# A hybrid decoder step with expert lookup on one core: a quarter of one tile's row sums moved to TensorE, that sum put ahead of the last tile's dots, and a weight chunk loaded later

## The chip, the core and the metric

The kernel runs on one core of a Trainium2 chip. The metric is device time in microseconds: 2613.91 us as the median of three runs (2613.0 to 2615.32). One more execution was profiled; all rows below are from that one.

## The reference, cut to what matters

The step takes 256 prompt tokens and 64 sample tokens (8 sequences of 8), each 2048 wide, through one decoder layer. The first half is an adaptive norm, an input projection, attention in three branches, a pooling mixer and an output projection. The change touches the second half, an expert lookup, and the adaptive gate that multiplies its result:

```python
def adaln(c, w_ada, b_ada):
    m = jax.nn.silu(c) @ w_ada + b_ada
    return m.reshape(c.shape[0], 6, D_MODEL)
...
    q = (xb @ peer_wq).reshape(PEER_TBLOCK, PEER_HEADS, 2, PEER_QDIM // 2)
    s = jnp.einsum('thpd,phkd->thpk', q, peer_subkeys, ...)
    s1, i1 = lax.top_k(s[:, :, 0], PEER_TOPK)
    s2, i2 = lax.top_k(s[:, :, 1], PEER_TOPK)
    ...                                  # top 16 of the 256 sums; eid: 16 experts a head
    g = jax.nn.softmax(sc, axis=-1)
    a = jax.nn.gelu(jnp.einsum('td,thkd->thk', xb, peer_u[eid], ...), approximate=False)
    return jnp.einsum('thk,thkd->td', (g * a), peer_v[eid])
...
y_prompt = x1 + mod_p[:, 5] * peer(h2, ...)
```

Each token so needs 8 x 16 = 128 rows of `peer_u` (dots with the token's state) and then the same 128 rows of `peer_v` (a weighted sum). A row is 2048 floats, 8 KB.

## The kernel before, in words

Tokens lie on the 128 partitions. Tile 0 and tile 1 are the prompt's two halves; tile 2 holds the 64 sample tokens twice, each copy doing 64 of their 128 rows. A "row" below is one gather: an indirect DMA that brings for each of the 128 tokens its own expert's 8 KB, 1 MB in all, from HBM into one buffer.

**Phases.** The gathers run in six phases, u for dots and v for sums: u0, v0 (128 rows each, tile 0), u1 (128, tile 1), u2 (64, tile 2), v1 (128, tile 1), v2 (64). The list is `PHASES`. The first three (`N_INLINE`) are unrolled and use a ring of six buffers; the last three are hardware loops over eight buffers with copied indices (`idxs`).

**Who does what.** GpSimd issues one indirect DMA per row, in order (L649 unrolled, L660 in the loops), each after the buffer's former row has been used: VectorE counts `s_rowfree` up by one per row. VectorE does a dot as one fused multiply-and-reduce (L1935 and L1972) and a sum as one multiply-add into `acc` (L1949 and L1975). Before each phase of sums ScalarE applies gelu to the dots (L798) and VectorE multiplies them by the softmax shares and clears `acc` (`weights`, L1919 and L1922).

**Work beside the rows.** After each unrolled row VectorE takes one step of a generator. Beside u0 that is the second half of tile 0's routing and the attention of tile 1; beside v0 the attention of the samples, the output projection and the first half of tile 1's routing; beside u1 `finish(0)` (tile 0's gate and residual, L1926 and L1927) and three halves of routing: `experts(1,1)`, `experts(2,0)`, `experts(2,1)`. One half of routing is a chain of searches for the 16 largest (L1701, L1706, L1712) and one-hot selections (L1743 to L1747), cut into 22 steps and ended by L1749. `experts(1,0)`, which gives the indices of the first rows of u1, starts beside v0 but mostly runs behind it.

**Weights.** SyncE loads weights in pieces of about 1 MB in the order of the list `pieces`, each when the slot it goes to is free; TensorE uses them in the same order and counts `s_free`. The sixth chunk of `w_ada` (16 pieces, `("ada", 5, c)`, L416, used in L945), from which the gate behind the experts is made, stands between tile 0's query weights (L422) and the input weights of tiles 1 and 2 (`ia`, L418, used in L1249 and L1252; `ib`, L420, used in L1260 to L1265). ScalarE copies the chunk (`chunk_out(5)`, L671), then takes the exponents of tile 0's routing (`expert_exp(0)`, L794, one instruction per half), then copies what `ia` gave (L806 to L808); TensorE's `ib` waits for these copies. At row 100 of u0 GpSimd's queue also issues four small bias loads for chunk 5 (L615) and two large copies from DRAM to DRAM.

Of the kernel before, what the change touches and what calls it, by code (L numbers as in the profile page):

```python
# [14 lines left out]
D = 2048  # L15
# [33 lines left out]
N_INLINE = 3  # L49
# [80 lines left out]
def build(nc, I, O, scratch):  # L130
    ctx = ExitStack()
    with ctx:
# [127 lines left out]
        rows_ring = view(0, NROW, D)  # L260
        loop_row = [view(R_W + 4096, D), view(R_W + 6144, D)] + [rows_ring[:, (LOOP_ROW0 + i) % NROW, :] for i in range(NROW)]
# [75 lines left out]
        s_stage, s_dots, s_gelu = sem("dots_staged"), sem("dots_ready"), sem("gelu_ready")  # L337
        s_facc, s_fold, s_y = sem("acc_ready"), sem("folded"), sem("y_ready")
# [32 lines left out]
        pieces += [("ada", 5, c) for c in range(NK)]  # L371
# [1077 lines left out]
        def _(dve):  # L1449
# [453 lines left out]
            def beside_dots1():  # L1903
# [6 lines left out]
                for t in (1, 2):  # L1910
                    shares(t)
# [107 lines left out]
```

## Time and profile before

| what | value |
|---|---|
| median of three runs | 2613.91 us |
| the profiled execution, its span | 2618.39 us, 2616.5 us |
| VectorE busy | 1821.2 us (70%) |
| GpSimd busy | 1183.0 us (45%) |
| TensorE busy, mostly in the first half | 1091.9 us (42%) |
| DMA, mean over the span | 361 GB/s |

The page cuts the span into 40 slices of 65.4 us. The digit of a slice is the busy share of an engine in tenths, and the row in GB/s is what all DMA moved. Where that row stands at 422 it does not rise any further in any slice but for one or two units. Slices 10 to 16 are u0, 17 to 23 v0, 24 to 29 u1 and the rest u2, v1 and v2.

### The profile page before, as it was taken

The page shows a single profiled execution, that of the slowest core. Times are in us where ns is not written, and L with a number is a line of the kernel's source. Part 1 is how long each engine was busy: PE and PEld are TensorE (multiplying, and loading weights), DVE is VectorE, ACT ScalarE, POOL GpSimd, SP SyncE. Part 2 cuts the span into 40 slices and gives each one's busy share as a digit, 9 for nine tenths or more (in the row PEclk, how much of TensorE's full clock was granted, in tenths as well). Part 3 has the DMA queues.
Part 4 walks back from the last instruction along what each step waited for, and adds up shares of the span by engine and source line. Part 5 has one row for each costly group of instructions (what it writes and reads, how often), then busy time and mean ns, then how long its engine had stood idle before and what let it go on. Part 6 is the DMA issues. An engine that isn't in the chain of part 4 may idle for free.

```text
span 2616.5 us, 17809 instructions
## 1 busy us (share of the span) xinstructions
PE 1091.9 (42%) x6075; PEld 621.9 (24%) x6077; DVE 1821.2 (70%) x2250; ACT 213.3 (8%) x573; POOL 1183.0 (45%) x690
## 2 busy tenths in 40 slices
PE   5699998787980543256975940000000000000000
PEld 2363544472330422243332940000000000000000
DVE  1010122136768977997558579999999999999998
ACT  3110022100010221121001020000000000000000
POOL 1000100002228645575223303334888888888784
PEclk9799899898995555566995975555555555555555
DMA  9949899769999989999997929887999999999997
GB/s 302 332 186 423 321 422 233 240 265 421 422 422 405 377 365 345 408 410 364 344 387 315 417 117 365 309 306 291 422 422 422 422 422 422 422 422 422 422 422 285
DMA packets 163160, 944.46 MB, mean 361 GB/s; under 512 B 34759, under 2 KB 44559, under 8 KB 56950
## 3 DMA queue, kind: packets, MB, share of 16 engines
q0 software_dynamic: 94912, 682.66, 65.1%
q1 hardware_dynamic: 68167, 260.74, 27.7%
q8 instruction: 48, 0.79, 0.1%
q14 instruction: 33, 0.27, 0.0%
HBM read 937.36 MB, written 10.26 MB: 362 GB/s over the span
## 4 chain that ended last, share of the span: by engine, by line
DVE 33%; DMA 22%; PE 21%; POOL 12%; issue 9%; SPq 2%; ACT 1%; POOLq 0%; DVEq 0%
DVE arena L1975 13%; DMA arena<-in_peer_u,arena 11%; DVE arena L1935 9%; POOL arena L649 6%; DMA arena<-in_w_out 6%; POOL arena L660 5%; PE PS L1426 3%; PE PS L995 3%; DVE arena L1949 3%; DMA arena<-in_w_ada 2%; DMA arena<-in_peer_v,arena 2%; PE PS L945 2%; PE PS L1232 2%; PE PS L1049 2%; DVE arena L1706 1%
## 5 line engine op out<-in xcount | busy, mean ns | idle before, releaser
L1935 DVE CUSTOM_DVE_ANT_0 arena<-arena 128x2048 f32<-128x2048 f32 x256 | 582.2, 2287 | 120.0 <-DMA arena<-in_peer_u,arena 118.9
L649 POOL DMA_INDIRECT arena<-in_peer_u,arena x256 | 407.4, 1591 | 561.9 <-DVE arena L1935 368.6
L1975 DVE SCALAR_TENSOR_TENSOR arena<-arena 128x2048 f32<-128x2048 f32 x192 | 451.6, 2352 | 11.9 <-DVE arena L1965 1.9
L1444 PE MATMUL PS<-arena 128*64 128x512 f32 x8 | 5.9, 903 | 1059.7 <-DVEq L1987 1059.7
L660 POOL DMA_INDIRECT arena<-in_peer_v,arena x192 | 408.2, 2126 | 70.0 <-issue 57.6
L1949 DVE SCALAR_TENSOR_TENSOR arena<-arena 128x2048 f32<-128x2048 f32 x128 | 300.9, 2351 | 113.3 <-DMA arena<-in_peer_v,arena 110.5
L649 POOL DMA_INDIRECT arena<-in_peer_v,arena x128 | 200.5, 1566 | 271.2 <-DVE arena L1949 235.5
L1444 PEld LDWEIGHTS PS<-arena 128*64 128x64 f32 x8 | 1.6, 213 | 1063.9 <-issue 1063.9
L1972 DVE CUSTOM_DVE_ANT_0 arena<-arena 128x2048 f32<-128x2048 f32 x64 | 146.2, 2292 | 11.4 <-DMA arena<-in_peer_u,arena 9.5
L660 POOL DMA_INDIRECT arena<-in_peer_u,arena x64 | 139.9, 2185 | 19.5 <-issue 19.5
L945 PE MATMUL PS<-arena 128*32 128x512 f32 x768 | 118.2, 715 | 64.4 <-DMA arena<-in_w_ada 61.0
L1404 PE MATMUL PS<-arena 128*128 128x512 f32 x256 | 123.7, 640 | 20.9 <-DMA arena<-in_w_out 20.4
L1701 DVE MAX8 arena<-arena 128x8 f32<-128x128 f32 (+1 forms) x144 | 37.4, 324 | 80.3 <-ACT arena L788 65.6
L1480 DVE COPY arena<-PS 128x120 f32<-128x120 f32 x4 | 0.9, 278 | 127.6 <-PE PS L995 127.6
L1426 PEld LDWEIGHTS PS<-arena 128*128 128x128 f32 x512 | 84.0, 191 | 0.4 <-issue 0.3
L1426 PE MATMUL PS<-arena 128*128 128x192 f32 x512 | 84.0, 327 | 0.0
L603 POOL DMA_DIRECT2D arena<-in_k_pool x1 | 0.8, 776 | 168.6 <-PE PS L995 168.6
L995 PE MATMUL PS<-arena 64*64 64x120 f32 (+1 forms) x1024 | 74.5, 307 | 0.0
L1404 PEld LDWEIGHTS PS<-arena 128*128 128x128 f32 x256 | 51.0, 204 | 94.2 <-issue 61.8
L928 ACT ACTIVATE arena<-arena 128x8 int32 x32 | 6.7, 210 | 762.6 <-DVE arena L1975 438.4
L995 PEld LDWEIGHTS PS<-arena 64*64 64x64 f32 x1024 | 61.6, 165 | 16.0 <-issue 5.0
L1260 PE MATMUL PS<-arena 128*128 128x512 f32 x128 | 60.9, 620 | 2.9 <-ACT arena L808 2.9
(343 smaller groups left out, 1737.4 us busy)
## 6 DMA issues: line engine op xcount, KB each, us to landing
arena<-in_w_ada SPq DMA_DIRECT2D x96, 1024.0 KB, 12.4
arena<-in_w_in SPq DMA_DIRECT2D x32, 1048.0 KB, 10.0
arena<-in_peer_wq SPq DMA_DIRECT2D x32, 1024.0 KB, 10.0
arena<-in_w_in SPq DMA_DIRECT2D x32, 768.0 KB, 12.3
arena<-in_w_out SPq DMA_DIRECT2D x16, 1024.0 KB, 36.6
arena<-in_w_out SPq DMA_DIRECT2D x32, 512.0 KB, 31.2
arena<-in_peer_u,arena POOLq DMA_INDIRECT x320, 11.5
arena<-in_peer_v,arena POOLq DMA_INDIRECT x320, 13.8
```

What stands on the lines that cost most here:

```text
L649: pool.indirect_dma_start(out=rows_ring[:, k % NROW, :], out_offset=None, in_=tables[kind], in_offset=bass.IndirectOffsetOnAxis(ap=ids[:, ...
L660: pool.indirect_dma_start(out=loop_row[s], out_offset=None, in_=tables[kind], in_offset=bass.IndirectOffsetOnAxis(ap=idxs[:, half, s:s + 1 ...
L945: last = mm(PS[32 * j:32 * j + 32, 6 if k in (0, 5) else 7, :], cT[:, c, :], w[:, j * SECTION:(j + 1) * SECTION], start=(c == 0), stop=(c ...
L995: last = mm(PS[h, bank, gp * 150:gp * 150 + n], WC[c][h, gp, l, :], src(h, 2 * c + gp, slice(l, l + step_to + 1, CMP_STRIDE)), start=(l == ...
L1049: mm(PS[:, n, :], hT0[:, c, :], w[:, n * 512:(n + 1) * 512], start=(c == 0), stop=(c == NK - 1))
L1260: mm(PS[:, 4 + n, :], x1_, w[:, o:o + 512], start=(c == 0), stop=(c == NK - 1))
L1404: last = mm(PS[:, 4 * h + 2 * k + m, :], OT12[:, c, k * 128:(k + 1) * 128], w[:, i, m * 512:(m + 1) * 512], start=(c == 0), stop=(c == NK ...
L1426: last = mm(PS[:, m // 2, (m % 2) * 192:(m % 2 + 1) * 192], w[:, m * 128:(m + 1) * 128], H2T_12[:, c, :], start=False, stop=(c == NK - 1 a ...
L1935: V.tensor_tensor_reduce(out=buf, in0=buf, in1=h2(t), scale=1.0, scalar=0.0, op0=ALU.mult, op1=ALU.add, accum_out=dots[:, t, r:r + 1]).the ...
L1949: V.scalar_tensor_tensor(out=acc[0], in0=rows_ring[:, k % NROW, :], scalar=dots[:, 0, r:r + 1], in1=acc[0], op0=ALU.mult, op1=ALU.add).the ...
L1972: V.tensor_tensor_reduce(out=buf, in0=buf, in1=h2(t), scale=1.0, scalar=0.0, op0=ALU.mult, op1=ALU.add, accum_out=stage_a[:, s:s + 1]).the ...
L1975: V.scalar_tensor_tensor(out=acc[t], in0=buf, scalar=stage_w[:, s:s + 1], in1=acc[t], op0=ALU.mult, op1=ALU.add).then_inc(s_rowfree, 1)
```

## The change

The phases become u0, v0, u1, v1, u2, v2, and the first four are unrolled. In v1 each fourth row (`PE_ROWS`: rows 3, 7, ... 119, thirty of 128) is summed on TensorE: two rows ahead VectorE writes a diagonal matrix of that row's weights (`diag`, two buffers), TensorE multiplies it with the row in four matmuls of 512 columns that add up in four PSUM banks over all thirty rows, and GpSimd's gather into that row's buffer waits for TensorE (`s_prow`). At the end VectorE adds the four banks to `acc[1]`. Tile 2's routing and `finish(0)` go from beside u1 to beside v1. Chunk 5 of `w_ada` is loaded behind the query weights of tiles 1 and 2, in three slots, and multiplied behind their scores; its bias loads go from GpSimd's queue to SyncE's, and tile 0's parked rows (`X1_0b`) come back behind them.

```diff
-N_INLINE = 3
+N_INLINE = 4
...
-        pieces += [("ada", 5, c) for c in range(NK)]
         pieces += [("ia", c, 1) for c in range(NK)] + [("ib", c, 1) for c in range(NK)]
...
         pieces += [("wq", c, 1) for c in range(NK)]
+        n_wq1 = len(pieces)
+        pieces += [("ada", 5, c) for c in range(NK)]
...
-        PHASES = [("u", 0), ("v", 0), ("u", 1), ("u", 2), ("v", 1), ("v", 2)]
+        PHASES = [("u", 0), ("v", 0), ("u", 1), ("v", 1), ("u", 2), ("v", 2)]
...
+        PE_ROWS = [BASE[3] + n for n in range(3, 120, 4)]
...
-            load(n_in1 + 2, len(pieces))
+            load(n_in1 + 2, n_wq1)
             sp.wait_ge(s_x1, 4 + 2)
+            load(n_wq1, len(pieces))
+            sp.wait_ge(s_adaC, 6)
+            bias_rows(sp, 5)
             sp.dma_start(X1_0b, parked).then_inc(s_backx, 16)
...
-                    wait(pool, s_rowfree, k - NROW + 1)
+                    if k - NROW in PE_ROWS:
+                        pool.wait_ge(s_prow, by_pe(k - NROW))
+                    elif k >= NROW:
+                        pool.wait_ge(s_rowfree, by_dve(k - NROW))
...
-            chunk_out(5)
             expert_exp(0)
...
-            pe.wait_ge(s_facc, 1)
+            for j, k in enumerate(PE_ROWS):
+                pe.wait_ge(s_diag, j + 1)
+                pe.wait_ge(s_row[k % NROW], 16 * (k // NROW + 1))
+                for n in range(4):
+                    last = mm(PS[:, n, :], diag[:, j % 2, :], rows_ring[:, k % NROW, n * SECTION:(n + 1) * SECTION],
+                              start=(j == 0), stop=(j == len(PE_ROWS) - 1))
+                last.then_inc(s_prow, 1)
...
             def beside_dots1():
+                yield from experts(1, 1)
+                yield from pause(2)
+                shares(1)
+
+            def beside_sums1():
+                yield
                 dve.wait_ge(s_g2, 8)
                 dve.wait_ge(s_backx, 16)
                 finish(0)
                 yield
-                for t, half in ((1, 1), (2, 0), (2, 1)):
-                    yield from experts(t, half)
-                for t in (1, 2):
-                    shares(t)
+                for half in range(2):
+                    yield from experts(2, half)
+                yield from pause(2)
+                shares(2)
                 sample_experts()
...
+                    if k + 2 in PE_ROWS:
+                        j = PE_ROWS.index(k + 2)
+                        wait(dve, s_prow, j - 1)
+                        V.tensor_scalar(diag[:, j % 2, :], ident, dots[:, t, r + 2:r + 3], None, ALU.mult).then_inc(s_diag, 1)
+                    if k in PE_ROWS:
+                        next(beside, None)
+                        continue
...
+            dve.wait_ge(s_prow, len(PE_ROWS))
+            link(V.tensor_tensor(acc[1], acc[1], PS[:, 0:4, :].rearrange("p a b -> p (a b)"), ALU.add))
+            dve.sem_inc(s_facc, 1)
+            finish(1)
```

Three places where the order of instructions changes. A line number is that of the version shown, and `x16` stands for sixteen like instructions in a row.

SyncE's queue around tile 0's query weights and the input weights, in the version before:

```order
L427 DMA arena<-in_w_out 64x2048 x4
L422 DMA arena<-in_peer_wq 128x2048 x16
L416 DMA arena<-in_w_ada 128x2048 x16
L418 DMA arena<-in_w_in 128x1536 x16
L420 DMA arena<-in_w_in 128x2096 x16
L512 DMA arena<-in_k_bias 128x4096
```

The same queue's end in the changed version:

```order
L427 DMA arena<-in_peer_wq 128x2048 x16
L421 DMA arena<-in_w_ada 128x2048 x16
L474 DMA arena<-in_b_ada 1x512 x4
L594 DMA arena<-parked_rows 128x2048
L598 DMA out_y_prompt<-arena 128x2048 x2
L600 DMA out_y_sample<-arena 64x2048
```

The sixteen pieces of `w_ada` have left the place ahead of `in_w_in` and stand behind the second set of query weights; the bias loads and the parked rows follow them.

ScalarE at the start of u0, before (L671 is the copy of the chunk, L794 the exponents of the routing, L806 to L808 the copies that let `ib` begin):

```order
L671 ACTIVATE arena<-PS 128x512
L794 ACT_TABLE_LOAD
L794 ACTIVATE arena<-arena 128x64 x2
L806 ACTIVATE arena<-PS 128x2x4x64
L807 ACTIVATE arena<-PS 64x2x4x64
L808 ACTIVATE arena<-PS 64x512
```

and in the changed version (L814 is the same exponents, L825 to L827 the same copies):

```order
L814 ACT_TABLE_LOAD
L814 ACTIVATE arena<-arena 128x64 x2
L825 ACTIVATE arena<-PS 128x2x4x64
L826 ACTIVATE arena<-PS 64x2x4x64
L827 ACTIVATE arena<-PS 64x512
```

Only the copy of the chunk is gone; the two exponents still stand ahead of the copies.

VectorE beside u1 in the version before, in a half of tile 2's routing (L1935 is a dot with the read of its result):

```order
L1741 TENSOR_TENSOR arena<-arena 128x64
L1743 TENSOR_TENSOR arena<-arena 128x1024
L1935 ISA arena<-arena 128x2048
L1935 ISA arena 128x1
L1745 TENSOR_TENSOR arena<-arena 128x1024
L1935 ISA arena<-arena 128x2048
L1935 ISA arena 128x1
L1747 TENSOR_REDUCE arena<-arena 128x64
```

and at the head of v1 in the changed version (L1994 is a row's sum, L1989 a diagonal matrix, L1962 and L1963 `finish(0)`, L1731 to L1742 the routing):

```order
L1958 MEMSET arena 128x2048
L1994 SCALAR_TENSOR_TENSOR arena<-arena 128x2048
L1989 TENSOR_SCALAR arena<-arena 128x128
L1994 SCALAR_TENSOR_TENSOR arena<-arena 128x2048
L1962 TENSOR_TENSOR arena<-arena 128x2048
L1963 TENSOR_TENSOR arena<-arena 128x2048
L1994 SCALAR_TENSOR_TENSOR arena<-arena 128x2048
L1731 MAX arena<-arena 128x8 x8
L1994 SCALAR_TENSOR_TENSOR arena<-arena 128x2048
L1736 MAX_INDEX arena<-arena 128x8 x4
L1989 TENSOR_SCALAR arena<-arena 128x128
```

Where a row goes to TensorE two steps of routing follow each other with no sum between them (the eight searches in one row), and a diagonal matrix is written once in four rows.

## Rows read from the trace of the kernel before

**Rows 1.** The page's 40 slices of 65.4 us, DMA share in tenths and GB/s.

```profile
DMA  9949899769999989999997929887999999999997
GB/s 302 332 186 423 321 422 233 240 265 421 422 422 405 377 365 345 408 410 364 344 387 315 417 117 365 309 306 291 422 422 422 422 422 422 422 422 422 422 422 285
```

**Rows 2.** By stretch: from:to us, PE, PEld, DVE, ACT, POOL busy, PEclk, DMA, GB/s.

```profile
598.00:1061.00 463.00, 247.68 (x952) 127.42 (x952) 358.20 (x532) 56.78 (x157) 215.08 (x137) 0.70 0.99 393
...
1535.00:1571.00 36.00, 5.76 (x50) 4.29 (x48) 29.72 (x110) 8.55 (x15) 0.73 (x1) 0.63 0.00 1
...
1571.00:1813.80 242.80, 0.00 (x0) 0.00 (x0) 236.51 (x475) 0.77 (x3) 82.31 (x74) 0.50 0.87 321
1813.80:1959.50 145.70, 0.00 (x0) 0.00 (x0) 136.78 (x121) 0.42 (x2) 125.43 (x59) 0.50 0.98 407
1959.50:2601.00 641.50, 0.00 (x0) 0.00 (x0) 611.20 (x342) 8.10 (x33) 537.30 (x252) 0.50 1.00 417
```

**Rows 3.** In order of time before u1: start us, us, what, [idle, releaser].

```profile
1539.49 0.87 DVE L1701 MAX8 arena<-arena 128x8 f32<-128x128 f32 x4 [14.34 <-ACT arena L912]
...
1570.27 0.94 POOL L649 DMA_INDIRECT arena<-in_peer_u,arena  x1 [54.20 <-DVEq L1751]
...
1575.75 2.29 DVE L1935 CUSTOM_DVE_ANT_0 arena<-arena 128x2048 f32<-128x2048 f32 x1 [5.82 <-DMA arena<-in_peer_u,arena]
```

**Rows 4.** VectorE from 1660 to 1735.5 us (dots; busy, mean ns), and ends of halves.

```profile
L1935 DVE CUSTOM_DVE_ANT_0 arena<-arena 128x2048 f32<-128x2048 f32 x22 | 50.1, 2279 | 0.2
...
L1749 DVE SCALAR_TENSOR_TENSOR arena<-arena x2: 221/221/221, 1735.5 to 1811.0; 128x64 int32<-128x64 f32 x2
```

**Rows 5.** Two neighbouring rows late in u1, in order of time.

```profile
1872.01 2.29 DVE L1935 CUSTOM_DVE_ANT_0 arena<-arena 128x2048 f32<-128x2048 f32 x1 [0.19 <-DMA arena<-in_peer_u,arena]
...
1874.50 2.29 DVE L1935 CUSTOM_DVE_ANT_0 arena<-arena 128x2048 f32<-128x2048 f32 x1 [0.18 <-DMA arena<-in_peer_u,arena]
```

**Rows 6.** TensorE, ScalarE and VectorE in order of time at the start of u0.

```profile
569.44 3.64 PE L945 MATMUL PS<-arena 128*32 128x512 f32 x32 [0.69 <-ACT arena L788]
...
617.35 1.98 PE L1249 MATMUL PS<-arena 128*128 128x512 f32 x4
...
621.12 1.98 PE L1249 MATMUL PS<-arena 128*128 128x512 f32 x4
...
683.69 5.37 PE L1260 MATMUL PS<-arena 128*128 128x512 f32 x8 [2.92 <-ACT arena L808]
...
679.89 0.26 ACT L794 ACTIVATE arena<-arena 128x64 f32<-128x64 f32 x1 [68.45 <-DVE arena L1741]
...
606.04 2.29 DVE L1935 CUSTOM_DVE_ANT_0 arena<-arena 128x2048 f32<-128x2048 f32 x1 [10.37 <-DMA arena<-in_peer_u,arena]
...
676.77 2.29 DVE L1935 CUSTOM_DVE_ANT_0 arena<-arena 128x2048 f32<-128x2048 f32 x1 [0.62 <-DMA arena<-in_peer_u,arena]
```

**Rows 7.** GpSimd and VectorE in order of time at row 100 of u0.

```profile
946.03 2.15 POOL L615 DMA_DIRECT2D arena<-in_b_ada  x4
...
974.47 2.29 DVE L1935 CUSTOM_DVE_ANT_0 arena<-arena 128x2048 f32<-128x2048 f32 x1 [13.45 <-DMA arena<-in_peer_u,arena]
```

**Rows 8.** Groups of VectorE over the whole span: count, busy us, mean ns, idle before.

```profile
L1975 DVE SCALAR_TENSOR_TENSOR arena<-arena 128x2048 f32<-128x2048 f32 x192 | 451.6, 2352 | 11.9 <-DVE arena L1965 1.9
...
L1639 DVE TENSOR_SCALAR arena<-arena 128x128 f32<-128x128 f32 x32 | 7.0, 282 | 0.3
...
L1927 DVE TENSOR_TENSOR arena<-arena 128x2048 f32<-128x2048 f32 x2 | 4.6, 2291 | 0.1
```

**Rows 9.** VectorE from u0's last dot to v0's first sum, in order of time.

```profile
1062.35 2.29 DVE L1935 CUSTOM_DVE_ANT_0 arena<-arena 128x2048 f32<-128x2048 f32 x1 [0.56 <-DMA arena<-in_peer_u,arena]
...
1068.15 4.74 DVE L1949 SCALAR_TENSOR_TENSOR arena<-arena 128x2048 f32<-128x2048 f32 x2
```

**Rows 10.** TensorE's four last matmuls, eight passes of 512 columns, in order of time.

```profile
2601.13 5.86 PE L1444 MATMUL PS<-arena 128*64 128x512 f32 x8 [1059.69 <-DVEq L1987]
```

**Rows 11.** DMA issues by line: count, median us from issue to landing.

```profile
arena<-in_peer_v,arena POOLq DMA_INDIRECT x320, 13.8
```

More of the change, by code:

```diff
@@ L284, in build @@
         s_cst, s_cin, s_x, s_gain = sem("consts_in"), sem("cond_in"), sem("x_in"), sem("gains_subkeys_in")
-        N_SLOT = 8 + 4 + 2
-        s_piece = [sem(f"piece_in{i}") for i in range(N_SLOT - 2)]
-        s_piece += s_piece[0:2]
+        N_SLOT = 8 + 4 + 3
+        s_piece = [sem(f"piece_in{i}") for i in range(N_SLOT - 3)]
+        s_piece += s_piece[0:3]
         s_free = sem("piece_used")
@@ L916, in _ @@
             expert_exp(1)
+            gelu(1)
             expert_exp(2)
@@ L1944, in _, with sum_rows @@
             weights(0)
-            beside = beside_sums()
-            for r in range(128):
-                k = 128 + r
-                dve.wait_ge(s_row[k % NROW], 16 * (k // NROW + 1))
-                V.scalar_tensor_tensor(out=acc[0], in0=rows_ring[:, k % NROW, :], scalar=dots[:, 0, r:r + 1], in1=acc[0], op0=ALU.mult, op1=ALU.add).then_inc(s_rowfree, 1)
-                dve.wait_ge(s_rowfree, k + 1)
-                next(beside, None)
-            for _ in beside:
-                pass
-            dot_rows(1, 256, beside_dots1())
+            def sum_rows(t, k0, beside):
+                for r in range(128):
+                    k = k0 + r
+                    if k + 2 in PE_ROWS:
[5 more added lines that the diff above has]
+                        continue
+                    dve.wait_ge(s_row[k % NROW], 16 * (k // NROW + 1))
+                    V.scalar_tensor_tensor(out=acc[t], in0=rows_ring[:, k % NROW, :], scalar=dots[:, t, r:r + 1], in1=acc[t], op0=ALU.mult, op1=ALU.add).then_inc(s_rowfree, 1)
+                    dve.wait_ge(s_rowfree, by_dve(k))
+                    next(beside, None)
+                for _ in beside:
+                    pass
+            sum_rows(0, 128, beside_sums())
+            dot_rows(1, 256, beside_dots1())
+            weights(1)
+            sum_rows(1, 384, beside_sums1())
+            dve.wait_ge(s_prow, len(PE_ROWS))
+            link(V.tensor_tensor(acc[1], acc[1], PS[:, 0:4, :].rearrange("p a b -> p (a b)"), ALU.add))
+            dve.sem_inc(s_facc, 1)
+            finish(1)
             for ph, (kind, t) in list(enumerate(PHASES))[N_INLINE:]:
-                base = BASE[ph]
-                turns = (base - LOOP_BASE) // 8
-                copies = (base - LOOP_BASE) // 16
+                base = by_dve(BASE[ph]) - 1
+                turns = (BASE[ph] - LOOP_BASE) // 8
+                copies = (BASE[ph] - LOOP_BASE) // 16
                 n = NROWS[t]
```

41 lines of the change are left out of this document (24 added, 17 removed).

## The prediction

> **What bounds the kernel now.** Read the slices first [rows 1]. From slice 28 on the GB/s row stands at 422 while no engine but VectorE has much to do: the gathers themselves are the limit there. One row's 1.0486 MB at 422 GB/s is 2.485 us, and late in u1 two neighbouring dots start 1874.50 - 1872.01 = 2.49 us apart, each after a short wait for its row [rows 5]. VectorE would need less: a sum is 2.352 us of work [rows 8], a dot 2.21 (2.28 with its overlap).
>
> Next, the stretches [rows 2] that fall short of 422. First, 1535 to 1571 us: no DMA at all (1 GB/s). VectorE runs the first half of tile 1's routing, whose result u1's first gather needs; it starts at 1539.49, that gather is issued at 1570.27 and its row is used at 1575.75 [rows 3]. Second, 1571 to 1813.8: 321 GB/s, with VectorE busy 236.5 of 242.8 us. Here routing steps stand between the dots; between the ends of two halves, 1811.0 - 1735.5 = 75.5 us pass, about the 22 dots and their 22 steps [rows 4], 3.4 us a row instead of 2.485. So in u1 VectorE is late, not the DMA. Third, u0 (598 to 1061): DMA share 0.99, but part of it is weights.
>
> What a change of the tail is worth is therefore not VectorE's time saved but DMA idle time saved.
>
> **The change part by part.** The sum is made in the profiled execution, 2618.4 us, which is 4.5 above the median of the runs; the difference is then taken from the median.
>
> *Routing out of u1.* One half takes 75.5 us where 22.5 rows by DMA alone take 55.9, so each half costs 19.6. Two of three leave: -39.2. `finish(0)` leaves too, two instructions of 2.29 [rows 8]: -4.6, and most of the shares, an estimate of -2 from instructions of some 0.3 us. Together -46. The third half stays.
>
> *Routing into v1.* A step costs 75.5/22 - 2.21 = 1.2 us. Of four rows three are sums at 2.385 (2.352 and the drain behind it, an estimate from the loop's pace), one is only a step, and one diagonal matrix is written, 0.28 [rows 8]: 7.2 + 4 x 1.2 + 0.3 = 12.3 us against 9.94 by DMA. So two halves, 44 rows, cost 44/4 x 2.36 = 26. Add `finish(0)` 4.6, shares and tile 2's copies 3, and the start of v1: from u0's last dot's end to v0's first sum 1068.15 - 1064.6 = 3.5 [rows 9], which now falls ahead of a stretch in which VectorE is the limit. 37 in all. Against that, the ring is nearly empty when v1 starts and full when the routing ends: four rows are then ahead, and with VectorE needing only 7.5 us for four rows behind it, that lead is used up, -9. Together +28. The rest of v1 stays at the gathers' pace, so the 30 sums saved on VectorE (30 x 2.35 = 70 us) bring nothing by themselves: they pay for the routing, no more.
>
> *TensorE's rows.* Each is four matmuls of two passes, eight passes of 512 columns. The last matmuls of the kernel, also eight, took 5.86 us [rows 10]; in u0 four passes of L1249 and six more take 3.77 [rows 6], which gives some 4 us for eight, or 8 at half that clock. I take 7.5, since TensorE's work in v1 has gaps. They lie beside the sums. A buffer's next row is due 6 x 2.485 = 14.9 us after the former one landed, and the quickest row was used 5.5 us after its issue [rows 3]: there are 9.4 us for the use. 7.5 fits: zero. Behind GpSimd's wait for such a buffer stand the gathers for buffers that may be free already; with two rows still on their way they catch up.
>
> *The last steps of v1.* One addition from PSUM (2.3 to 2.8 us, by the nearest additions of that size) and `finish(1)`, 4.6, delay u2's first dot, while eight buffers, 19.9 us of gathers, fill. The same place before v2 cost nothing that 1959.5 to 2601 us shows (417 GB/s): zero.
>
> *The weight chunk.* 16 pieces, 40 us of DMA, leave the time ahead of and in u0. That is not 40 us of gain. In the version before, twelve of them came while VectorE ran tile 0's routing from about 569 us on, before the first dot (606.04). Now `ia` pieces come there, which TensorE takes in 3.77 us each (621.12 - 617.35), so eight of them. Then `ib` begins only after ScalarE's copies, and ahead of these in ScalarE's queue stands the second exponent of `expert_exp(0)`: it ran at 679.89, when VectorE had reached that step at the seventeenth dot (676.77), and `ib` began at 683.69 [rows 6]. That wait is hidden today because `ia` ends at about the same time. With the chunk gone `ia` ends near 634, and the exponent is late next. The dots reach it faster, though not by much: until about 640 a row still shares the DMA with weights (4.42 us each, (676.77 - 606.04)/16), some eight rows; from there nine rows at the 3.4 us of VectorE's pace: 670 instead of 679.9. So `ib` and all behind it come 10 us earlier, and some 2 us more because its first four pieces are in by then: -12 in u0, with both ends -40 (all DMA time back) and 0.
>
> *Bias loads.* GpSimd's four (2.15 us at 946.03) stand ahead of row 100's gather, and VectorE then waits 13.45 us [rows 7]: -2.
>
> *Where the chunk goes.* Three slots; the first pieces wait for the query weights to be used, then TensorE takes them behind the scores, near 1540. At 2.5 us a piece thirteen more come by about 1577, nearly all in the 36 us without DMA. The last two or three meet u1's first gathers: +4. The parked rows and bias rows that follow fall where VectorE is the limit; bounds from the nearest rows, 0 to 7 us. `finish(0)` needs them only in v1, over 300 us later.
>
> Sum: -46 + 28 - 12 - 2 + 4 = -28. 2618.4 becomes 2590; from the median 2613.9, **2586 us**.
>
> The Trainium skill, in "SBUF — State Buffer", section "SBUF: two separate sides", says that VectorE, while it runs certain fp32 copies on two ports, keeps GpSimd from writing the descriptors of its DMAs. If the diagonals counted as such, GpSimd would lose up to 30 x 0.28 = 8.5 us, and the sum would be 2594; no run here shows it, for TENSOR_SCALAR beside gathers bound by DMA does not stand in the rows.
>
> The skill's "DMA: Bandwidth & Descriptors", section "Specifications", puts what HBM gives one core at about 358 GB/s. By that a row would take 2.93 us, a routing half in u1 would cost 9.6 instead of 19.6, and the gain would be nearer to 8 us. The trace shows 422 GB/s over twelve slices, and the measurement decides.
>
> **The rivals.** (1) *The chunk's whole 40 us come back*: the first part of u0 is full of DMA, 0.99, and any byte taken away is time. Against it stands the exponent at 679.89. Then 2586 - 28 = 2558 us.
>
> (2) *No change to speak of*: the routing costs as much in v1 as in u1. For it: steps beside sums end with a wait that dots don't have, and run alone the half took 30.8 us from 1539.49 to 1570.27, 5 more than 22 x 1.2. Then two halves cost 10 more, the lead of 9 does not come, and u0 gives 5 instead of 12: 2586 + 26 = 2612 us.
>
> (3) *Slower: TensorE's rows hold the ring.* If a gather under load needs longer than 14.9 - 7.5 = 7.4 us from issue to use, each TensorE row behind the routing, 18 or so, makes its buffer's next row late. For it: the median to landing is 13.8 us for these rows [rows 11]. Against it: that median holds four rows queued ahead, 9.9 us, and 13.8 - 9.9 is 3.9. At 4 us late, 18 rows cost 72: 2658 us. It decides from 7.4 us on.
>
> (4) GpSimd held up by the diagonals: 2594 us at most, inside the forecast's range.
>
> **How the numbers follow.** Forecast 0.56 (with 4 as 0.04 in it), its own range 2572 to 2602; rival 1 0.19; rival 2 0.17; rival 3 0.08. The range of 8 in 10 reaches from 2553, below rival 1, to 2612, rival 2's middle. Within 0.2% of before means 2608.7 to 2619.1, what a measurement of this kernel can tell from no change. Rival 2 gives 0.11 to that and 0.03 each to the two sides; with the forecast and rival 1 faster has 0.78, same 0.11, slower 0.11.
>
> **What would show it.** In the new profile: `ib`'s first matmul near 674 us, right behind the second exponent, and u0 about 14 us shorter (wrong if `ib` starts near 640). The DMA no longer at zero between 1535 and 1571, but some 300 GB/s or more. u1 about 345 us from first gather to last dot (389 before), 422 GB/s after its first third. v1 about 345 us, below 422 only in its first 45 rows. TensorE's rows near 7.5 us each, and in the later part of v1 sums 2.5 us apart with gaps only at TensorE's rows. VectorE about 60 us less busy, and the time not shorter by that. The prediction is wrong if u2 or v2 take longer than their 64 rows at 2.485, or if v1's later rows come at more than 2.6 us each.

## The result and the profile after

The changed kernel takes 2597.28 us (median of four runs, 2593.12 to 2599.3) against 2613.94 before: ratio 0.992, interval 0.9898 to 0.9941. Measured again beside later experiments it gave 0.9918 (0.9904 to 0.9932). The forecast was 28 us faster; some 17 to 23 us came, with most of the parts as forecast and one that the prediction did not have. The profiled execution took 2596.01 us, 22.4 less than that of before, and the sums below are made against it.

The page's slices after (64.9 us each), the same two rows as [rows 1]:

```profile
DMA  9949899759999989999998989999999999999897
GB/s 296 329 178 422 321 420 277 225 191 382 389 419 397 378 359 347 412 411 343 338 397 319 418 310 392 355 422 422 422 401 340 349 408 416 422 422 422 368 422 302
```

Two things are new. The low values of the routing (365, 309, 306, 291 in the row of before) are now two pairs, 392 and 355 in u1, 340 and 349 in v1. And the third slice from the end shows 368, where before all stood at 422. The stretches [rows 2], in the same columns (from:to us, PE, PEld, DVE, ACT, POOL busy, PEclk, DMA, GB/s):

```profile
598.00:1061.00 463.00, 213.62 (x896) 120.04 (x894) 375.30 (x552) 58.33 (x163) 210.00 (x137) 0.66 0.98 387
1535.00:1571.00 36.00, 18.04 (x80) 1.77 (x72) 23.47 (x55) 0.60 (x1) 7.49 (x8) 0.55 0.99 391
1562.40:1899.70 337.30, 6.27 (x28) 1.50 (x24) 318.32 (x368) 7.70 (x13) 247.40 (x127) 0.51 0.98 403
1900.00:2000.00 100.00, 47.65 (x64) 18.37 (x64) 98.14 (x193) 1.68 (x3) 34.52 (x33) 0.69 0.95 362
2000.00:2100.00 100.00, 49.39 (x68) 19.34 (x69) 86.67 (x107) 0.26 (x1) 49.79 (x36) 0.72 0.94 359
2100.00:2200.00 100.00, 61.28 (x82) 23.68 (x81) 72.30 (x41) 0.00 (x0) 57.84 (x41) 0.70 1.01 418
2200.00:2300.00 100.00, 19.36 (x30) 7.24 (x28) 90.12 (x63) 0.84 (x4) 74.53 (x41) 0.62 1.01 422
...
2400.00:2500.00 100.00, 0.00 (x0) 0.00 (x0) 88.41 (x49) 1.48 (x7) 75.86 (x38) 0.50 0.94 387
```

The hole before u1 is filled (391 GB/s instead of 1). v1 (1900 to 2256) runs at 360 for 200 us, then at 418 to 422. The turn from u2 to v2 lies in the last row.

Read as distances between first rows, in us:

| stretch | before | after | difference |
|---|---|---|---|
| start to u0's first dot | 606.04 | 600.82 | -5.2 |
| that dot to v0's first sum | 462.1 | 448.0 | -14.1 |
| that sum to the last step of `experts(1,0)` | 501.6 | 502.0 | +0.4 |
| that step to u1's first dot | 6.0 | 11.6 | +5.5 |
| u1's first dot to its last | 381.0 | 335.0 | -46.0 |
| u1's last dot to v2's last sum | 641.6 | 678.8 | +37.2 |

These add to -22.2, all of the difference but 0.2. For the last line the shortfall against 422 GB/s gives the split: 60, 63 and 4 GB/s below 422 in three stretches of 100 us are 127/422 x 100 = 30 us in v1, and 35 below it from 2400 to 2500 are 8.3 us. The stretch of before lay within 5 GB/s of 422 [rows 2].

ScalarE and TensorE in order of time at `ib`'s start, as in [rows 6]:

```profile
671.23 0.26 ACT L814 ACTIVATE arena<-arena 128x64 f32<-128x64 f32 x1 [85.11 <-DVE arena L1771]
...
674.21 5.88 PE L1279 MATMUL PS<-arena 128*128 128x512 f32 x8 [45.96 <-ACT arena L827]
```

The second exponent ran at 671.23 and `ib` began at 674.21: 670 and 674 were forecast. VectorE and GpSimd before u1, as in [rows 3]:

```profile
1550.86 0.23 DVE L1779 SCALAR_TENSOR_TENSOR arena<-arena 128x64 int32<-128x64 f32 x1
...
1551.41 0.94 POOL L668 DMA_INDIRECT arena<-in_peer_u,arena  x1 [56.67 <-DVEq L1781]
...
1562.41 2.29 DVE L1971 CUSTOM_DVE_ANT_0 arena<-arena 128x2048 f32<-128x2048 f32 x1 [11.32 <-DMA arena<-in_peer_u,arena]
```

The first row was needed at once and came after 11.32 us instead of 5.82: it shared the DMA with the last pieces of the chunk. The turn from u2 to v2, GpSimd and ScalarE in order of time:

```profile
2394.43 2.18 POOL L680 DMA_INDIRECT arena<-in_peer_u,arena  x1 [0.30 <-issue]
...
2411.25 0.26 ACT L818 ACTIVATE arena<-arena 128x64 f32<-128x64 f32 x1 [38.62 <-DVEq L2034]
2411.50 0.39 ACT L949 ACTIVATE arena<-arena 128x8 int32 x2
...
2412.60 0.94 POOL L680 DMA_INDIRECT arena<-in_peer_v,arena  x1 [15.99 <-ACT arena L949]
```

GpSimd is idle for 16 us, with buffers coming free, because it waits for the indices (L949). ScalarE copies them behind tile 2's gelu (L818), and the gelu waits for u2's last dot. Before, v1 stood between u2 and v2, so each gelu's dots were long done when it came up. There v1's first gather was issued ahead of u2's last dot (2115.8 us):

```profile
2106.84 2.18 POOL L660 DMA_INDIRECT arena<-in_peer_v,arena  x1 [0.30 <-issue]
```

### The profile page after: what moved, and what is told of

Read it like the earlier page. It is cut to its first block, busy times and chain, and to the rows that moved or that the text cites. A ratio compares the mean times of both kernels' runs of the same rounds, so it can differ in the third digit from the quotient of the medians.

```text
span 2594.2 us, 17761 instructions
## 1 busy us (share of the span) xinstructions
PE 1273.0 (49%) x6317; PEld 690.3 (27%) x6317; DVE 1758.1 (68%) x2243; ACT 212.3 (8%) x559; POOL 1111.4 (43%) x686
## 4 chain that ended last, share of the span: by engine, by line
DVE 25%; PE 24%; DMA 22%; POOL 16%; issue 9%; SPq 2%; ACT 1%; POOLq 0%; DVEq 0%; ACTq 0%
POOL arena L668 11%; DMA arena<-in_peer_u,arena 10%; DVE arena L1994 7%; DVE arena L1971 6%; POOL arena L680 5%; DMA arena<-in_w_out 5%; DMA arena<-in_peer_v,arena 5%; PE PS L1445 3%; PE PS L1016 3%; DMA arena<-in_w_ada 3%; PE PS L1166 2%; PE PS L966 2%; PE PS L1253 2%; PE PS L1468 2%; PE PS L1070 2%
## 5 line engine op out<-in xcount | busy, mean ns | idle before, releaser
L668 POOL DMA_INDIRECT arena<-in_peer_u,arena x256 | 441.3, 1724 | 475.3 <-DVE arena L1971 275.9
L1994 DVE SCALAR_TENSOR_TENSOR arena<-arena 128x2048 f32<-128x2048 f32 x226 | 530.9, 2349 | 159.8 <-DMA arena<-in_peer_v,arena 155.1
L668 POOL DMA_INDIRECT arena<-in_peer_v,arena x256 | 379.7, 1483 | 442.2 <-DVE arena L1994 329.1
L1468 PE MATMUL PS<-arena 128*128 128x512 f32 x240 | 177.7, 909 | 476.3 <-DMA arena<-in_peer_v,arena 400.7
L1468 PEld LDWEIGHTS PS<-arena 128*128 128x128 f32 x240 | 68.6, 300 | 586.1 <-issue 499.9
L2027 DVE SCALAR_TENSOR_TENSOR arena<-arena 128x2048 f32<-128x2048 f32 x64 | 150.5, 2352 | 11.3 <-DMA arena<-in_peer_v,arena 5.6
L680 POOL DMA_INDIRECT arena<-in_peer_v,arena x64 | 132.8, 2075 | 35.2 <-issue 19.2
L680 POOL DMA_INDIRECT arena<-in_peer_u,arena x64 | 132.6, 2073 | 23.7 <-issue 21.5
L1423 PE MATMUL PS<-arena 128*128 128x512 f32 x256 | 122.6, 636 | 25.6 <-DMA arena<-in_w_out 25.0
L1731 DVE MAX8 arena<-arena 128x8 f32<-128x128 f32 (+1 forms) x144 | 37.3, 324 | 83.1 <-ACT arena L808 65.8
L1279 PE MATMUL PS<-arena 128*128 128x512 f32 x128 | 61.4, 624 | 46.0 <-ACT arena L827 46.0
L1445 PEld LDWEIGHTS PS<-arena 128*128 128x128 f32 x512 | 83.3, 190 | 0.3 <-issue 0.3
L1423 PEld LDWEIGHTS PS<-arena 128*128 128x128 f32 x256 | 50.7, 203 | 98.2 <-issue 61.1
## 6 DMA issues: line engine op xcount, KB each, us to landing
arena<-in_w_in SPq DMA_DIRECT2D x32, 768.0 KB, 11.6
arena<-in_w_out SPq DMA_DIRECT2D x32, 512.0 KB, 23.6
```

The source lines that it names most:

```text
L668: pool.indirect_dma_start(out=rows_ring[:, k % NROW, :], out_offset=None, in_=tables[kind], in_offset=bass.IndirectOffsetOnAxis(ap=ids[:, ...
L680: pool.indirect_dma_start(out=loop_row[s], out_offset=None, in_=tables[kind], in_offset=bass.IndirectOffsetOnAxis(ap=idxs[:, half, s:s + 1 ...
L1279: mm(PS[:, 4 + n, :], x1_, w[:, o:o + 512], start=(c == 0), stop=(c == NK - 1))
L1423: last = mm(PS[:, 4 * h + 2 * k + m, :], OT12[:, c, k * 128:(k + 1) * 128], w[:, i, m * 512:(m + 1) * 512], start=(c == 0), stop=(c == NK ...
L1445: last = mm(PS[:, m // 2, (m % 2) * 192:(m % 2 + 1) * 192], w[:, m * 128:(m + 1) * 128], H2T_12[:, c, :], start=False, stop=(c == NK - 1 a ...
L1468: last = mm(PS[:, n, :], diag[:, j % 2, :], rows_ring[:, k % NROW, n * SECTION:(n + 1) * SECTION], start=(j == 0), stop=(j == len(PE_ROWS) ...
```

## The experiments

Ratios are to the kernel before on the same chip, with 95% intervals, five rounds each. The kernel before had medians of 2615.1 us (beside e1 to e4), 2618.4 (e5 to e8) and 2617.8 (e9, e10 and the changed kernel again). The traces give a second scale: where nothing in v1 is edited (the changed kernel twice, e1, e2, e4), u1's last dot to u2's first takes 357.2 to 359.8 us, so a difference there counts from about 3 us on.

| run | us | ratio | interval |
|---|---|---|---|
| the changed kernel, first measurement | 2597.28 | 0.992 | 0.9898 to 0.9941 |
| e1, chunk back at its old place | 2605.91 | 0.9967 | 0.9956 to 0.9977 |
| e2, v2's indices ahead of gelu | 2589.99 | 0.9909 | 0.9893 to 0.9926 |
| e3, routing beside every second row of v1 | 2571.23 | 0.9838 | 0.9823 to 0.9852 |
| e4, exponent behind the copies | 2597.33 | 0.9941 | 0.9926 to 0.9957 |
| e5, no TensorE rows | 2620.62 | 0.9997 | 0.9982 to 1.0012 |
| e6, TensorE rows only beside the routing | 2594.12 | 0.9909 | 0.9894 to 0.9924 |
| e7, e2 and e3 | 2566.97 | 0.9799 | 0.9786 to 0.9813 |
| e8, e7 and six more matmuls a row | 2563.97 | 0.98 | 0.9787 to 0.9814 |
| e9, e7 and `finish(0)` late | 2564.27 | 0.9803 | 0.9788 to 0.9818 |
| e10, e7 to e9 and u1's routing spread | 2562.16 | 0.9795 | 0.9779 to 0.9812 |
| the changed kernel again | 2595.07 | 0.9918 | 0.9904 to 0.9932 |

**e1: the chunk back at its old place.** The bias loads stay on SyncE's queue.

```diff
+        pieces += [("ada", 5, c) for c in range(NK)]
         pieces += [("ia", c, 1) for c in range(NK)] + [("ib", c, 1) for c in range(NK)]
...
-        pieces += [("ada", 5, c) for c in range(NK)]
...
+            chunk_out(5)
             expert_exp(0)
...
-            chunk_out(5)
             for i in range(8):
...
+            ada(5, 0, NK)
             for c in range(NK):
                 w = need("ia", c, 1)
...
-            ada(5, 0, NK)
...
```

> The changed kernel with one part undone: the sixteen pieces of chunk 5 stand ahead of the input weights of tiles 1 and 2 again. In the changed kernel's trace row 60 of u0 and everything behind it stands 18.9 us earlier than before, and the first gather of u1, issued at 1551, needs 11.3 us instead of 5.8. Theory 1 (this part alone did both): undoing it costs 19 - 5.5 = 13.5 us, 2597 becomes about 2611; v0's first sum is back near 1067 us, ib's first matmul near 684. Theory 2 (u0's gain comes from the bias loads that left GpSimd's queue, which stay away here): about 2597 - 5.5 = 2592. Theory 3 (u0's gain is lost behind v0): no change, 2597.

Measured 2605.91 us, 0.9967. VectorE at the start of tile 1's routing and of u1, as in [rows 3]:

```profile
1536.18 0.87 DVE L1732 MAX8 arena<-arena 128x8 f32<-128x128 f32 x4 [13.20 <-ACT arena L932]
...
1572.48 2.29 DVE L1972 CUSTOM_DVE_ANT_0 arena<-arena 128x2048 f32<-128x2048 f32 x1 [5.85 <-DMA arena<-in_peer_u,arena]
```

u0's first dot to v0's first sum is 463.1 us again (462.1 before, 448.0 changed), the first row of u1 comes after 5.85 us again, and u1 starts 10 us later than in the changed kernel. So the chunk's new place is worth 15 us in u0 and costs 5.5 before u1. Theory 1 holds, a few us smaller than expected (12 by the ratios, 9.5 by these two stretches). The bias loads, which are still away from GpSimd here, are worth nothing that this stretch shows.

**e4: the second exponent behind the copies.**

```diff
-            expert_exp(0)
+            expert_exp(0, [0])
             used(act, "ia", NK - 1, 1)
...
             A(Z2[0:TS, COL_C:COL_C + 512], PS[0:TS, 3, :], copy).then_inc(s_z1, 1)
+            expert_exp(0, [1])
             act.wait_ge(s_zms, 3)
...
```

> The changed kernel with the second exponent of tile 0's routing behind the copies that let ib begin, so that ib begins when ia ends (near 630 us instead of 674). Theory 1 (the first half of u0 is full of DMA, 423 GB/s from 600 to 640 and 379 from 640 to 680; the order of weights and rows in it doesn't matter): only the 4 us that 640 to 680 lacks come back, 2592 to 2597. Theory 2 (ib's start holds all that is behind it, as the prediction's 12 us in u0 were worked out): up to 28 us faster, the rest of the chunk's 40 us, 2570 or less.

Measured 2597.33 us, 0.9941: no gain against the changed kernel. TensorE's first matmuls of `ib`:

```profile
628.85 5.12 PE L1280 MATMUL PS<-arena 128*128 128x512 f32 x8 [2.88 <-ACT arena L827]
```

The DMA of three stretches (columns as in [rows 2]), in the changed kernel and then in e4:

```profile
640.00:680.00 40.00, 5.79 (x10) 2.49 (x10) 38.09 (x77) 4.16 (x7) 12.05 (x11) 0.52 0.95 379
680.00:760.00 80.00, 80.00 (x280) 36.22 (x279) 59.00 (x56) 0.23 (x1) 29.07 (x21) 1.00 1.01 418
760.00:860.00 100.00, 25.75 (x124) 19.09 (x122) 84.30 (x97) 12.56 (x28) 57.77 (x31) 0.55 0.99 380
```

```profile
640.00:680.00 40.00, 40.00 (x140) 17.95 (x137) 30.51 (x64) 1.54 (x2) 8.52 (x8) 1.00 1.01 422
680.00:760.00 80.00, 42.53 (x153) 19.12 (x151) 58.68 (x55) 2.42 (x6) 33.69 (x20) 0.80 1.02 409
760.00:860.00 100.00, 14.88 (x82) 13.35 (x83) 89.44 (x100) 9.90 (x23) 76.06 (x34) 0.50 0.88 353
```

`ib` begins 45 us earlier and nothing else gains by it. Weights come first and rows later (the exponent itself runs at 677.59 instead of 671.23), and what 640 to 680 gains is missing from 680 on (409 GB/s against 418, then 353 against 380). From u0's first dot to v0's first sum 452.2 us pass, not fewer than the 446.0 to 449.6 of the executions whose u0 is that of the changed kernel. Theory 2 falls: u0 does not hang on `ib`'s start. Of theory 1 the order of weights and rows is borne out; the 4 us that it expected back did not come.

**e2: v2's first indices ahead of the gelu.**

```diff
+                src = eid[:, t].rearrange("p a b -> p (a b)") if t < 2 else eid_s
                 if kind == "v":
+                    act.wait_ge(s_rowfree, by_dve(BASE[ph]) - 1 - 8)
+                    A(idxs[:, 0, :], src[:, 0:8], copy).then_inc(s_idx, 1)
                     gelu(t)
-                src = eid[:, t].rearrange("p a b -> p (a b)") if t < 2 else eid_s
-                with act.Fori(0, NROWS[t] // 16, 1) as it:
+                    act.wait_ge(s_rowfree, by_dve(BASE[ph]) - 1)
+                    A(idxs[:, 1, :], src[:, 8:16], copy).then_inc(s_idx, 1)
+                with act.Fori(1 if kind == "v" else 0, NROWS[t] // 16, 1) as it:
```

> The changed kernel with the first copies of v2's indices put ahead of tile 2's gelu in ScalarE's queue. In the changed kernel GpSimd issues nothing from 2396.6 to 2412.6 us, because these copies stand behind a gelu that waits for u2's last dot, and from 2400 to 2500 the DMA moves 387 GB/s instead of 422. Theory 1 (that queue order is a new wait at the join of u2 and v2): the hole closes, 422 GB/s there, 8 us faster, about 2589. Theory 2 (VectorE's turn from dots to sums sets the join, and the sums of 2.35 us catch up behind it): 0 to 2 us, 2595 to 2597.

Measured 2589.99 us, 0.9909. ScalarE's copy, GpSimd's first gather of v2, and the stretch:

```profile
2392.16 0.21 ACT L945 ACTIVATE arena<-arena 128x8 int32<-128x8 int32 x1 [19.58 <-DVE arena L2028]
...
2398.21 2.18 POOL L680 DMA_INDIRECT arena<-in_peer_v,arena  x1 [0.30 <-issue]
```

```profile
2400.00:2500.00 100.00, 0.00 (x0) 0.00 (x0) 94.44 (x51) 1.19 (x6) 84.43 (x41) 0.50 1.01 422
```

The gathers run on through the turn, 422 GB/s. From u2's last dot (2409.7) to v2's last sum (2570.9) 161.2 us pass instead of 167.8. The interval overlaps that of the changed kernel; the trace settles it. All executions without the edit take 167.2 to 167.8 us for this stretch and all with it 161.1 or 161.2, and e7 against e3 (0.9799 and 0.9838, intervals apart) repeats it in time: theory 1, some 7 us. That ScalarE takes its instructions strictly in order is also what the Trainium skill states in "PSUM — Partial Sum Buffer", section "Engine vs sequencer instructions"; the 16 us above are its price here.

**e3: tile 2's routing beside every second row of v1.**

```diff
-                        next(beside, None)
+                        if t == 0 or r % 2 == 1:
+                            next(beside, None)
```

(at both places in `sum_rows`)

> The changed kernel with one step of tile 2's routing beside every second row of v1 instead of beside every row. Theory 1 (v1 loses DMA time only because routing comes in one burst of 1.2 us a row, where four rows leave VectorE 9.94 - 7.44 = 2.5 us free): two steps in four rows fit, VectorE needs 9.84 us for four rows, and the gathers stay at 422 GB/s from the start. v1 loses 30 us by the GB/s of its first 200 us; some 8 of them, finish(0) and the turn at the start, stay: 20 to 25 us faster, 2572 to 2577. Theory 2 (TensorE's rows hold the ring's buffers, 5.3 to 6.8 us each, or GpSimd's descriptors are slower beside VectorE's diagonals): spreading moves nothing, 2597, and the low GB/s last to the end of v1. Theory 3 (the loss is a sum of steps, wherever they stand): 2597 as well, with 390 GB/s all through v1.

Measured 2571.23 us, 0.9838: by the ratios 21 us less than the changed kernel, by the medians 24 to 26. The same stretches of v1:

```profile
1900.00:2000.00 100.00, 51.60 (x72) 19.69 (x72) 97.05 (x146) 0.79 (x2) 61.86 (x38) 0.72 1.01 412
2000.00:2100.00 100.00, 60.30 (x80) 23.19 (x80) 94.96 (x134) 0.00 (x0) 62.84 (x40) 0.69 1.01 412
2100.00:2200.00 100.00, 62.17 (x80) 24.01 (x80) 84.68 (x70) 0.26 (x1) 62.98 (x41) 0.68 1.01 412
```

No step of the routing was removed, and 360 became 412. From u1's last dot to u2's first 335.4 us pass instead of 359.0. So most of the 30 us that v1 loses comes from the burst: VectorE has 2.5 us free in four rows (9.94 by the gathers less 7.44 for three sums and a diagonal), and one step a row asks for 4.8. Theories 2 and 3 fall for most of it; what is left, 412 against 422, is taken up in e6, e8 and e9.

**e5: no TensorE rows.**

```diff
-        PE_ROWS = [BASE[3] + n for n in range(3, 120, 4)]
+        PE_ROWS = []
...
-            link(V.tensor_tensor(acc[1], acc[1], PS[:, 0:4, :].rearrange("p a b -> p (a b)"), ALU.add))
...
```

> The changed kernel with no row on TensorE: VectorE sums all 128 rows of v1, tile 2's routing stays beside them, one step a row. Theory 1 (the routing's burst is VectorE's time, and TensorE's rows carry part of it): a row then takes 2.385 + 1.2 = 3.59 us instead of 12.3/4 = 3.08, over 46 rows 23 us more, less 2.3 for the addition from PSUM and 1 to 2 for waits on TensorE: 2617. Theory 2 (the ring is what TensorE's rows hold up, 40 us of GpSimd's waits from 2100 to 2230 us): faster, 2590 or less. Theory 3 (they do neither): 2595 to 2597.

Measured 2620.62 us, 0.9997, with a wide scatter (2611 to 2630 us; its profiled execution lost some 9 us ahead of u0). v1 by the trace:

```profile
1900.00:2000.00 100.00, 0.00 (x0) 0.00 (x0) 97.27 (x145) 1.85 (x3) 38.11 (x29) 0.50 0.90 330
2000.00:2100.00 100.00, 0.00 (x0) 0.00 (x0) 98.33 (x149) 0.26 (x1) 38.51 (x29) 0.50 0.84 295
2100.00:2200.00 100.00, 0.00 (x0) 0.00 (x0) 97.06 (x42) 0.00 (x0) 87.20 (x43) 0.50 1.01 418
```

u1's last dot to u2's first takes 379.9 us, 20.9 more than with them. Theory 1, with its 23 less 3. Without the TensorE rows, and with one step of routing a row, the change brings nothing that can be told from the kernel before.

**e6: TensorE rows only beside the routing.**

```diff
-        PE_ROWS = [BASE[3] + n for n in range(3, 120, 4)]
+        PE_ROWS = [BASE[3] + n for n in range(3, 52, 4)]
```

> The changed kernel with TensorE's rows only in the first 52 of v1's 128 rows (13 instead of 30), where the routing stands beside them. Theory 1 (behind the routing v1 runs at the gathers' pace either way): no change but 1 us, 2595 to 2597, and 422 GB/s instead of 418 from 2100 to 2230 us. Theory 2 (VectorE with every row of 2.385 us can't use up the ring's lead): 3 to 5 us slower, 2600 to 2602.

Measured 2594.12 us, 0.9909, not to be told apart from the changed kernel by ratio. From 2100 to 2200 us the DMA moves 422 GB/s instead of 418:

```profile
2100.00:2200.00 100.00, 0.00 (x0) 0.00 (x0) 94.43 (x42) 0.00 (x0) 87.81 (x41) 0.50 1.01 422
```

u1's last dot to u2's first is 356.1 us, 1 to 4 below the five executions with an unedited v1. GpSimd's waits from u1's end to u2 in the changed kernel (us in total, times, longest):

```profile
POOL arena L668 <- DVE arena L1994: 96.6, 37, 4.0
POOL arena L668 <- PE PS L1468: 53.9, 17, 3.9
```

In e6 the second line is absent altogether, though 13 rows still go to TensorE beside the routing: there the buffers that GpSimd waits for are VectorE's. The later 17 rows therefore bring nothing and cost 1 to 4 us by the trace: theory 1.

**e7: e2 and e3 together.**

> The changed kernel with two edits together: the routing's steps beside every second row of v1, and v2's first index copies ahead of tile 2's gelu. Theory 1 (two places, each DMA time by itself): the sum of both, 8 + 27 = 35 us less than the changed kernel, about 2562. Theory 2 (the spread rows leave the second hole smaller, or the other way round): 2566 to 2571.

Measured 2566.97 us, 0.9799. By the traces the two add up: e3 takes 23.6 us out of v1 and e2 6.6 out of the turn, 30.2 together, and from u1's last dot to v2's last sum e7 takes 649.7 us instead of 678.8, 29.1 less. So they are separate, as theory 1 says, but its 35 us were too many: the time lies in theory 2's 2566 to 2571, and taken alone it would not tell the theories apart.

**e8: TensorE kept busy between its rows.**

```diff
                 last.then_inc(s_prow, 1)
+                for n in range(6):
+                    mm(PS[:, 5, :], ident, GB2[:, 0, 0:SECTION], start=True, stop=True)
```

> The version with both edits, and six more matmuls of 512 columns behind each of TensorE's rows, of data that nobody reads, so that TensorE doesn't stand idle for 4 us between its rows. With the steps spread, v1 runs at 412 GB/s, and GpSimd waits for TensorE 26 times in 280 us (70 us) while a row there takes 5.3 to 6.8 us at mixed clock. Theory 1 (the hold of TensorE's rows is what the 412 lacks, and the clock stays granted): eight passes at 0.43 us take some 3.5 us, v1 returns to about 420 GB/s, up to 7 us faster than the version with both edits. Theory 2 (VectorE's 9.84 us for four rows is the limit): no change. Theory 3 (the clock isn't granted any longer for it): the added matmuls come before the next row, each row starts late, and v1 gets slower by 5 us or more for each row after the ring's lead is gone, over 50 us in all.

Measured 2563.97 us, 0.98 against 0.9799 of e7: no difference that can be told. TensorE near 2000 us in e7, and then in e8 (L1472 is a row, L1476 the added matmuls):

```profile
2001.97 5.37 PE L1472 MATMUL PS<-arena 128*128 128x512 f32 x8 [4.71 <-DMA arena<-in_peer_v,arena]
```

```profile
2009.47 3.67 PE L1472 MATMUL PS<-arena 128*128 128x512 f32 x8 [1.11 <-DMA arena<-in_peer_v,arena]
2012.98 5.31 PE L1476 MATMUL PS<-arena 128*128 128x512 f32 x12
```

From 1960 to 2060 us, again e7 and then e8:

```profile
1960.00:2060.00 100.00, 54.45 (x80) 20.99 (x80) 95.98 (x133) 0.26 (x1) 58.14 (x40) 0.81 1.01 415
```

```profile
1960.00:2060.00 100.00, 88.53 (x198) 37.17 (x196) 96.51 (x136) 0.26 (x1) 62.45 (x40) 0.98 1.01 419
```

With idle gaps of 4.7 us a row takes 5.37 us, and the mean granted clock is 0.81, between the two levels of 1.2 and 2.4 GHz; with gaps of 1.1 us it takes 3.67, and the mean is 0.98, nearly all of it at 2.4. So the clock came, and theory 3 falls. v1 hardly moved: u1's last dot to u2's first takes 334.7 us against 336.6 in e7 and 335.4 in e3, whose v1 is the same, at 413 to 419 GB/s. TensorE's hold of the buffers became shorter but did not go: GpSimd still waits for it 22 times, 39.9 us in all from 1900 to 2240 us (27 times and 67.0 us in e7). Between theories 1 and 2 the cause of the rest is open.

**e9: `finish(0)` behind the routing; e10: everything.**

```diff
             def beside_sums1():
-                yield
-                ...
-                finish(0)
-                yield
                 for half in range(2):
                     yield from experts(2, half)
...
                 sample_experts()
+                yield
+                ...
+                finish(0)
```

> The version with both edits, and finish(0) behind tile 2's routing in v1 instead of ahead of it. Theory 1 (at the head of v1 VectorE is the limit and the ring empty, so finish(0)'s 4.6 us are DMA time; behind the routing VectorE has 2 us free in four rows): 4 us faster than the version with both edits, about 0.978 of before instead of 0.980; from u1's last dot to 1960 us more than 407 GB/s. Theory 2 (what v1 lacks of 422 GB/s is TensorE's hold of the ring alone): no change.

Measured 2564.27 us, 0.9803: no change by ratio. Its head of v1:

```profile
1890.00:1960.00 70.00, 30.12 (x45) 11.76 (x46) 67.28 (x105) 1.59 (x2) 43.43 (x28) 0.72 1.01 421
1960.00:2060.00 100.00, 53.86 (x80) 20.53 (x79) 95.87 (x143) 0.26 (x1) 63.45 (x39) 0.77 1.00 409
```

The head gets its 421 GB/s (408 over the same stretch in e7), and the next 100 us give part of it back (409 against 415). u1's last dot to u2's first takes 334.2 us against 335.4 and 336.6 in e3 and e7. So `finish(0)` does take DMA time at the head, as theory 1 says, but of its 4 us no more than 1 to 2 are left at the end of v1, too little to tell from none.

e10 takes e7's edits, e8's, e9's, and in `dot_rows`:

```diff
-                    next(beside, None)
+                    if t == 0 or r % 2 == 1:
+                        next(beside, None)
```

> All edits together: both joins, the six added matmuls behind each TensorE row, finish(0) behind the routing, and experts(1,1) beside every second row of u1 instead of every row. In u1 the 22 steps then stand beside 44 rows: 44 x 2.28 + 26.4 = 126.7 us of VectorE against 109.3 of DMA, 17.4 lost instead of 19.6. Theory 1 (the losses are separate DMA times): 2 us from u1, 4 from finish(0), 2 to 3 from the matmuls, so 8 to 9 us under the version with both edits, 0.976 to 0.977 of before. Theory 2 (they overlap): 0.978 to 0.980.

Measured 2562.16 us, 0.9795, the lowest of all, but not to be told apart from e7 to e9; by the time it is theory 2. By the trace u1's first dot to its last takes 332.7 us (337.1 in e7) and v1 333.0 (336.6), 8 us less together, which would be theory 1. But these two profiled executions took 2559.57 and 2567.47 us, further apart than the medians, so it stays open whether the small edits add up.

**The changed kernel again, unedited.**

> The changed kernel itself, unedited, beside the two others and the kernel before on one chip: 0.992 of before (0.990 to 0.994) if its first measurement holds.

It held: 0.9918.

## Why the prediction was right, and where not

| term | forecast | measured | from |
|---|---|---|---|
| routing out of u1 | -46 | -46 | u1's first to last dot |
| routing into v1 | +28 | +30 | GB/s of v1 |
| u0, with the bias loads | -14 | -14 | first dot to first sum |
| chunk meets u1's first rows | +4 | +5.5 | wait before u1 |
| TensorE's rows | 0 | +1 to +4, inside the 30 | e6 |
| addition and `finish(1)` | 0 | 0 | 422 GB/s, 2200 to 2300 us |
| turn from u2 to v2 | no term | +8 | GB/s there; 7 by e2 |
| ahead of u0 | no term | -5 | differs from run to run |

*u1 and v1.* The view that carried both sums is right: the price of routing is DMA time, the difference between VectorE's need and 2.485 us a row. e3 and e5 show it from both sides: one spreads VectorE's steps, the other gives it the 30 sums back. The half of routing that stays in u1 costs 19.4 us there (335.0 less 127 rows of 2.485), against 19.6.

*u0.* The number came, and `ib` began where it was forecast, but the reason was wrong, so the number is luck. The step said that `ib` and all behind it come 10 us earlier because ScalarE's exponent does. e4 starts `ib` 45 us earlier still and gains nothing. An account by bytes fits, though no run tests it by itself: of the 40 us that the chunk takes, the DMA lost again what it could not fill. The mean over all of u0 [rows 2] hid it. From 570 to 600 us, before and after:

```profile
570.00:600.00 30.00, 17.37 (x112) 2.52 (x104) 25.02 (x96) 0.00 (x0) 3.07 (x4) 0.81 0.96 394
```

```profile
570.00:600.00 30.00, 30.00 (x82) 9.19 (x80) 22.89 (x80) 0.26 (x1) 4.81 (x5) 1.00 0.66 223
```

The changed kernel moves 223 GB/s (394 before), since `ia` is taken at TensorE's pace of 3.77 us a piece: 12 us. Another 4 are lost from 540 to 570 (124 against 176), 4 from 640 to 680 and 7 from 760 to 860. 40 - 27 leaves 13; this is rough, since the stretches are cut by time and the same work shifts by 5 to 19 us between the two kernels. The bias loads' -2 was too much: the wait of 13.45 us in [rows 7] is 12.79 in the changed kernel, where the two large copies still stand in GpSimd's queue.

*The turn from u2 to v2* is the step that failed: the prediction has no term for it, which puts it at nothing without a reason. It followed the join of v1 and u2, by "the same place before v2" in the version before, and that zero held. The join of u2 and v2 is new: before, v1's 128 rows stood between the last dot of u2 and the gelu that needs it. Exchanging two phases put a producer next to its consumer, through a third engine: VectorE's last dot, ScalarE's gelu, ScalarE's index copies, GpSimd's gathers. The argument looked at VectorE and GpSimd and left out ScalarE's queue, which the phase list also orders. The prediction's own sign of being wrong, u2 or v2 longer than their 64 rows at 2.485 us, came true here: from u2's last dot to v2's last sum 167.8 us pass, and 64 rows are 159.0. e2 brings it to 161.2.

*TensorE's rows.* 7.5 us were taken for one; the 240 passes keep TensorE busy for 177.7 us, 5.9 us a row, and rows of eight span 5.3 to 6.8. The step to that figure does not come out as written: ten passes in 3.77 us are 3.0 for eight, not 4, though eight then took 3.67 in e8. Use and allowance fit, as forecast (5.9 us of 9.4), yet GpSimd waits for late rows, 54 us in all, and that costs the 1 to 4. Behind the routing v1 so stands at 418 GB/s, where the prediction saw 422.

*The rivals.* (1) 40 us did not come back, and not because of the exponent. (2) Routing did not cost the same in v1 as in u1: 30 for two halves and `finish(0)` against 46 out. (3) The ring was held, at 1 to 4 us instead of 72. With a use of 5.9 us the rival's line lies at 14.9 - 5.9 = 9.0 us for a gather under load, and the cost fits a time below it; that time was not measured. (4) was not tried by itself; e6 leaves out 17 diagonals together with their rows, and 4 us bounds both. On the DMA's ceiling the Trainium skill has a second statement beside the 358 GB/s that the prediction quoted: "Perfetto Trace Analysis", section "Roofline", puts a core that has the memory to itself at about 120% of that. The 422 here are 118%, so the trace agrees.

## What to carry to other kernels

Price work that stands beside a transfer-bound loop by the time it takes beyond the loop's slack per row, and place it no denser than that slack: with the same 44 steps v1 lacked 30 us at one a row and 7 at one in two rows. When two phases change places, follow every engine's queue over the new joins, also that of the engine that is idle nearly all the time: index copies behind a gelu that waited for its dots held the gathers for 16 us. An early start of one stage need not be worth anything (45 us brought none in e4); count the bytes that move and the holes that open.

## What was not expected of the hardware

With TensorE rows and spread routing in it, v1 stays at 412 to 418 GB/s over 1900 to 2220 us (e3 and e7 to e10), where e6 without these rows stands at 422 from 2100 to 2400. At a mean clock of 0.96, when a row near 2010 us is used in 3.67 us, it is still 415 (e8). Why is open.

VectorE waited 11.3 us for a first row whose gather shared the DMA with the last weight pieces, and 5.8 to 5.9 us where the DMA was empty (1 GB/s or less ahead of it, before and in e1).

The same instructions ahead of u0 end at different times: u0's first dot stands between 598.1 and 609.6 us over the eleven profiled executions that have the chunk at its new place. That is why differences under 5 us are read from stretches of the trace here.
